# Expert blocks of 96 slots, bias products on four row groups, and fused activation limits in a mixture-of-experts layer

### What does this kernel compute?

```python
SEQ, D_MODEL, N_EXPERTS, TOP_K, D_FF_EXPERT = 512, 1024, 32, 4, 1024
logits = (h @ w_router + b_router)
top_val, top_idx = lax.top_k(logits, TOP_K)
gate = jax.nn.softmax(top_val, axis=-1)
def expert_block(xb, e):
    gu = xb @ w_gate_up[e] + b_gate_up[e]     # (tokens, 1024) @ (1024, 2048)
    g, lin = jnp.split(gu, 2, axis=-1)
    g = jnp.minimum(g, 7.0)
    lin = jnp.clip(lin, -7.0, 7.0)
    act = g * jax.nn.sigmoid(1.702 * g) * (lin + 1.0)
    return act @ w_down[e] + b_down[e]        # (tokens, 1024) @ (1024, 1024)
x = x + sum over the 4 chosen experts of gate * expert_block(h)
```

### What was edited?

An expert gets 96 slots in place of 128, so the table of slots has 6 blocks of 32 columns in place of 4. Tokens and activations are turned with 96 columns into operands that keep 128 columns, the last 32 filled with zeros by GpSimd. The biases are split early in the mixers by GpSimd and written to HBM, with 1 added to the biases of the up half; six small DMAs per expert bring their parts to partitions 0, 32, 64 and 96, and a bias product there has three rows. Four VectorE operations of the activation become three, placed between the tenth and the twelfth weight tile, and ScalarE's sigmoid reads the products before their limit. The first expert's activations are turned in the middle of the second expert's gate and up products. The diff, cut to its core:

```diff
--- before
+++ after
@@ sizes @@
-BLK = 128
-NBLK = SEQ // BLK
+BLK = 96
+NBLK = -(-SEQ // BLK)
 COLS = NBLK * E
@@ mixer's steps @@
-            if any(x in part for x in (("unit", "o0", 1, 0), ("unit", "o1", 0, 0))):
-                steps.append(("bias", sum(x[0] == "bias" for x in steps)))
@@ buffers @@
-        ebias = sb("ebias", [3 * E, 3 * FF], BF16, 198)
-        braw = sb("braw", [3 * E, 3 * FF], F32, 170)
-        pick = sb("pick", [3 * E, E * P], BF16, 146)
-        xg = sb("xg", [P, D], F32, 142)
+        raw_gu = sb("raw_gu", [P, 512], F32, 80)
+        raw_dn = sb("raw_dn", [2 * E, 512], F32, 82)
+        part_gu = sb("part_gu", [P, 3, 512], BF16, 84)
+        part_dn = sb("part_dn", [2 * E, 3, 512], BF16, 87)
+        b_gu = sb("b_gu", [P, 512], BF16, 198)
+        b_dn = sb("b_dn", [P, 512], BF16, 199)
+        xg = sb("xg", [BLK, D], F32, 142)
         xh = sb("xh", [P, KD, P], F32R, 158)
...
+        bgu_d = nc.dram_tensor("b_gate_up_parts", (4, E, 3, 512), BF16).ap()
+        bdn_d = nc.dram_tensor("b_down_parts", (2, E, 3, 512), BF16).ap()
+        SIG_LIMIT = 1.0 / (1.0 + math.exp(-ALPHA * LIMIT))
+        AHEAD = BUFS - 1
@@ experts_sync: the loads' queue @@
+            def load_gu_bias(e, done):
+                for n in range(4):
+                    sp_.dma_start(b_gu[32 * n:32 * n + 3, :], bgu_d[n, e]).then_inc(done, 16)
+
+            def load_dn_bias(e, done):
+                for n in range(2):
+                    sp_.dma_start(b_dn[32 * n:32 * n + 3, :], bdn_d[n, e]).then_inc(done, 16)
...
+                for n in range(PER):
                     load(e, n)
+                    if n == 0:
+                        sp_.wait_ge(e_used, 1 if isinstance(e, int) and e == 1 else e * PER - (DN - 1) - PER)
+                        load_gu_bias(e, bgu_in)
+                    if n == PER - 2:
+                        sp_.wait_ge(e_used, e * PER - (DN - 1))
+                        load_dn_bias(e - 1, bdn_in)
@@ routing_act @@
             def sig(e):
-                act.wait_ge(gm_done, e + 1)
-                act.activation(sg[:, :], gm[:, :], ACT.Sigmoid, scale=ALPHA).then_inc(sg_done, 1)
+                act.wait_ge(e_used, GU if isinstance(e, int) and e == 0 else e * PER + (GU - DN))
...
+                act.activation(sg[:, :].rearrange("p (b n) -> p b n", b=2), ps[0:BLK, 0:2, :], ACT.Sigmoid, scale=ALPHA).then_inc(sg_done, 1)
...
+                if isinstance(e, int) and e == 0:
+                    for n in range(EARLY, GU):
+                        hi_split(0, n)
+                        if n == BUFS - 1:
+                            x_hi(0)
+                    for n in range(AHEAD):
+                        hi_split(1, n)
+                    sig(0)
+                    x_hi(1)
+                    return
@@ routing_pe @@
             def turn_a(e):
...
                 for k in range(KD):
-                    mm = pe.transpose(ps[:, 6 + k // 4, (k % 4) * P:(k % 4 + 1) * P], ac[:, k * P:(k + 1) * P], ident[:, :])
+                    mm = pe.transpose(ps[:, 6 + k // 4, (k % 4) * BLK:(k % 4 + 1) * BLK], ac[:, k * P:(k + 1) * P], ident[0:BLK, 0:BLK])
                 mm.then_inc(a_turned, 1)
+
+            def gate_up_bias():
+
+                for n in range(4):
+                    pe.matmul(ps[:, n, :], onesb[32 * n:32 * n + 3, :], b_gu[32 * n:32 * n + 3, :], start=True, stop=False)
+
+            def down_bias():
+
+                for n in range(2):
+                    pe.matmul(ps[:, 4 + n, :], onesb[32 * n:32 * n + 3, :], b_dn[32 * n:32 * n + 3, :], start=True, stop=False)
 
             def run_gu(e):
                 if not (isinstance(e, int) and e == 0):
                     pe.wait_ge(gu_free, e * 2)
-                for n in range(4):
-                    pe.matmul(ps[:, n, :], pick[:, bass.ds(e * P, P)], ebias[:, 512 * n:512 * n + 512], start=True, stop=False)
+                pe.wait_ge(bgu_in, (e + 1) * 64)
+                gate_up_bias()
                 pe.wait_ge(x_split, e + 1)
                 for k in range(GU):
                     pe.wait_ge(w_lo, at(e, k) + 1)
...
                     mm.then_inc(e_used, 1)
+                    if isinstance(e, int) and e == 1 and k == GU - DN - 1:
+                        turn_a(0)
@@ body of routing_pe @@
                 turn_x(e + 1)
                 if not (isinstance(e, int) and e == 0):
                     run_dn(e - 1, e, GU)
-                turn_a(e)
+                    turn_a(e)
@@ routing_dve @@
-            def clamp_gate(e):
-
-                dve.wait_ge(e_used, e * PER + (GU - DN) if not (isinstance(e, int) and e == 0) else GU)
-                dve.tensor_scalar(gm[:, :].rearrange("p (b n) -> p b n", b=2), ps[:, 0:2, :], LIMIT, None, ALU.min).then_inc(gm_done, 1)
-
-            def clip_up(e):
-                dve.tensor_scalar(lc[:, :].rearrange("p (b n) -> p b n", b=2), ps[:, 2:4, :], -LIMIT, LIMIT, ALU.max, ALU.min).then_inc(gu_free, 2)
-                dve.wait_ge(gu_free, (e + 1) * 2)
-                dve.wait_ge(gm_done, e + 1)
-                dve.scalar_tensor_tensor(lc[:, :], lc[:, :], 1.0, gm[:, :], ALU.add, ALU.mult).then_inc(lin_done, 1)
-
-            def finish_act(e):
-                dve.wait_ge(lin_done, e + 1)
+            def activate(e):
+
+                dve.wait_ge(e_used, GU if isinstance(e, int) and e == 0 else e * PER + (GU - DN))
+                lc2 = lc[:, :].rearrange("p (b n) -> p b n", b=2)
+                dve.tensor_scalar(lc2, ps[0:BLK, 2:4, :], 1.0 - LIMIT, 1.0 + LIMIT, ALU.max, ALU.min).then_inc(gu_free, 1)
+                dve.wait_ge(gu_free, 2 * e + 1)
                 dve.wait_ge(sg_done, e + 1)
-                dve.tensor_tensor(ac[:, :], lc[:, :], sg[:, :], ALU.mult).then_inc(ac_done, 1)
+                dve.scalar_tensor_tensor(lc2, ps[0:BLK, 0:2, :], LIMIT, lc2, ALU.min, ALU.mult).then_inc(gu_free, 1)
+                dve.wait_ge(gu_free, 2 * e + 2)
...
+                dve.scalar_tensor_tensor(ac[:, :], sg[:, :], SIG_LIMIT, lc[:, :], ALU.min, ALU.mult).then_inc(ac_done, 1)
@@ routing_pool @@
-            after(pool.memset(pick[:, :], 1.0))
-            pick3 = pick[:, :].rearrange("p (e n) -> p e n", n=P)
-            for q in range(3):
-                part = pick3[q * E:(q + 1) * E]
-                i_ = pool.affine_select(out=part, in_=part, compare_op=ALU.is_equal, fill=0.0, base=0, pattern=[[-1, E], [0, P]],
-                                        channel_multiplier=1)
...
+            pool.wait_ge(logit_done, NT)
+            for part in (xh, xl, ah):
+                pool.memset(part[:, :, BLK:P].bitcast(F32), 0.0).then_inc(pads, 1)
@@ gpsimd, in the mixer @@
+            pool.wait_ge(unit_done, UNIT["mk", 1, 3])
+            for n in range(4):
+                pool.dma_start(raw_gu[n * E:(n + 1) * E, :], a["b_gate_up"][0][:, 512 * n:512 * n + 512]).then_inc(raw_in, 16)
+            for n in range(2):
+                pool.dma_start(raw_dn[n * E:(n + 1) * E, :], a["b_down"][0][:, 512 * n:512 * n + 512]).then_inc(raw_in, 16)
+            pool.wait_ge(raw_in, 16 * 6)
+            after(pool.tensor_scalar(raw_gu[2 * E:4 * E, :], raw_gu[2 * E:4 * E, :], 1.0, None, ALU.add))
+            for raw, part in ((raw_gu, part_gu), (raw_dn, part_dn)):
+                for q in range(3):
+                    after(pool.tensor_copy(part[:, q, :], raw[:, :]))
+                    if q < 2:
+                        after(pool.tensor_tensor(raw[:, :], raw[:, :], part[:, q, :], ALU.subtract))
+            pool.dma_start(bgu_d.rearrange("n e q f -> (n e) q f"), part_gu[:, :, :]).then_inc(parts_out, 16)
+            pool.dma_start(bdn_d.rearrange("n e q f -> (n e) q f"), part_dn[:, :, :]).then_inc(parts_out, 16)
...
             pool.wait_ge(gl_done, KD)
-            for q in range(3):
-                pool.dma_start(braw[q * E:(q + 1) * E, 0:2 * FF], a["b_gate_up"][0]).then_inc(braw_in, 16)
-                pool.dma_start(braw[q * E:(q + 1) * E, 2 * FF:3 * FF], a["b_down"][0]).then_inc(braw_in, 16)
...
-            raw, parts = braw[:, 2 * FF:3 * FF], ebias[:, 2 * FF:3 * FF]
-            for q in range(3):
-                mine = slice(q * E, (q + 1) * E)
-                for _ in range(q):
-                    after(pool.tensor_copy(parts[mine], raw[mine]))
-                    after(pool.tensor_tensor(raw[mine], raw[mine], parts[mine], ALU.subtract))
-                i_ = pool.tensor_copy(parts[mine], raw[mine])
...
```

More of the change, by code:

```diff
@@ L12 @@
+import math
 from contextlib import ExitStack
@@ L240, in build @@
         el = sb("el", [P, BUFS, 2048], F32R, 96)
-        ebias = sb("ebias", [3 * E, 3 * FF], BF16, 198)
-        braw = sb("braw", [3 * E, 3 * FF], F32, 170)
-        pick = sb("pick", [3 * E, E * P], BF16, 146)
-        xg = sb("xg", [P, D], F32, 142)
+        raw_gu = sb("raw_gu", [P, 512], F32, 80)
[5 more added lines that the diff above has]
+        xg = sb("xg", [BLK, D], F32, 142)
         xh = sb("xh", [P, KD, P], F32R, 158)
         xl = sb("xl", [P, KD, P], F32R, 162)
```

(121 more changed lines are left out.)

73 lines of the change are left out of this document (34 added, 39 removed).

### What does the profiler show before the change?

How to read it: one execution, slowest core, us unless ns; L and a number is a source line. 1 busy time by engine, 2 the same in 40 slices (tenths; PEclk the granted TensorE clock), 3 DMA queues, 4 the chain that set the end, 5 groups by cost and what they waited for, 6 DMA issues and landing times.

```text
span 1811.1 us, 22113 instructions
## 1 busy us (share of the span) xinstructions
PE 1716.9 (95%) x7858; PEld 1389.0 (77%) x7858; DVE 1409.8 (78%) x1127; ACT 1089.9 (60%) x965; POOL 224.2 (12%) x187
## 2 busy tenths in 40 slices
PE   6999999999997689999999999999999999999995
PEld 5777766667885578888888888888888888888884
DVE  5672543344449769999999999999999999999994
ACT  6543233461231357777777777777777777777772
POOL 2000000000017001112111111211121112111110
PEclk9999999999998889999999999999999999999998
DMA  7223211103252459999999999999999999999993
GB/s 244 94 91 95 70 47 47 47 24 116 93 160 101 162 225 351 384 374 364 380 390 363 369 373 386 355 378 381 374 369 382 378 371 360 387 386 363 365 379 117
DMA packets 105799, 484.25 MB, mean 267 GB/s; under 512 B 10784, under 2 KB 10784, under 8 KB 72864
## 3 DMA queue, kind: packets, MB, share of 16 engines
q1 hardware_dynamic: 93712, 449.87, 63.4%
q0 software_dynamic: 10752, 29.13, 7.6%
q10 hardware_dynamic: 1296, 4.72, 0.7%
HBM read 471.09 MB, written 23.59 MB: 273 GB/s over the span
## 4 chain that ended last, share of the span: by engine, by line
PE 88%; DVE 7%; ACT 3%; issue 1%; POOL 0%; ACTq 0%; DVEq 0%; POOLq 0%
PE ps L666 39%; PE ps L682 19%; PE ps L1144 18%; PE ps L653 2%; PE ps L660 2%; PE ps L646 1%; PE ps L1193 1%; PE ps L1205 1%; PE ps L1216 1%; PE ps L675 1%; DVE braw L1378 1%; DVE wl L1271 1%; PE ps L1155 1%; DVE el L738 0%; PE ps L1164 0%
## 5 line engine op out<-in xcount | busy, mean ns | idle before, releaser
L738 DVE TENSOR_TENSOR el<-ring,eh 128x2048 fp32r<-128x2048 f32 x384 | 862.4, 2285 | 78.6 <-ACT eh L502 76.6
L502 ACT ACTIVATE eh<-ring 128x2048 fp32r<-128x2048 f32 x384 | 730.0, 1920 | 197.4 <-PE ps L666 146.9
L666 PE MATMUL ps<-eh,xh 128*128 128x512 f32 x1024 | 282.5, 398 | 4.1 <-DVE xl L802 4.1
L666 PE MATMUL ps<-el,xh 128*128 128x512 f32 x1024 | 274.8, 390 | 0.0
L666 PE MATMUL ps<-eh,xl 128*128 128x512 f32 x1024 | 274.8, 390 | 0.0
L666 PEld LDWEIGHTS ps<-eh,xh 128*128 128x128 f32 x1024 | 193.7, 189 | 47.7 <-DVE xl L802 4.6
L666 PEld LDWEIGHTS ps<-el,xh 128*128 128x128 f32 x1024 | 193.1, 189 | 40.5
L666 PEld LDWEIGHTS ps<-eh,xl 128*128 128x128 f32 x1024 | 192.8, 188 | 40.2
L682 PE MATMUL ps<-eh,ah 128*128 128x512 f32 x512 | 164.9, 403 | 0.0
L1271 DVE TENSOR_TENSOR wl<-ring,wh 128x2048 fp32r<-128x2048 f32 x40 | 91.6, 2290 | 87.8 <-ACT wh L1001 87.8
L1144 PE MATMUL ps<-hh,wh 128*128 128x512 f32 x384 | 158.8, 414 | 0.0
(11 more groups left out here) (270 smaller groups left out, 2016.9 us busy)
## 6 DMA issues: line engine op xcount, KB each, us to landing
ring<-in_w_gate_up_dram SPq DMA_DIRECT2D x256, 1024.0 KB, 8.9
ring<-in_w_down_dram SPq DMA_DIRECT2D x128, 1024.0 KB, 8.7
ring<-in_w_in_dram SPq DMA_DIRECT2D x26, 1024.0 KB, 5.1
ring<-in_w_mem_kv_dram SPq DMA_DIRECT2D x4, 1024.0 KB, 6.9
ring<-in_w_o_dram SPq DMA_DIRECT2D x4, 1024.0 KB, 5.1
acc_scratch<-x ACTq DMA_DIRECT2D x5, 512.0 KB, 5.5
xm<-in_x_dram SPq DMA_DIRECT2D x4, 512.0 KB, 10.8
ring<-in_w_br_sb_dram SPq DMA_DIRECT2D x2, 1024.0 KB, 4.9
```

The source lines that it names most:

```text
L502: act.activation(eh[:, n % BUFS, :], ring[:, n % SLOTS, :], ACT.Copy).then_inc(w_hi, 1)
L666: mm = pe.matmul(ps[:, n, :], x_[:, k, :], w_[:, k % BUFS, 512 * n:512 * n + 512], start=False, stop=(k == GU - 1 and z_ == 2))
L738: dve.tensor_tensor(el[:, n % BUFS, :], ring[:, n % SLOTS, :], eh[:, n % BUFS, :].bitcast(F32), ALU.subtract).then_inc(w_lo, 1)
```

### How long did it take before?

| what | value |
|---|---|
| median of 3 runs | 1819.05 us (1818.69 to 1819.73) |
| profiled execution, its own time | 1812.82 us |
| span of its profile | 1811.1 us |
| TensorE busy | 1716.9 us (95%) |
| VectorE busy | 1409.8 us (78%) |
| ScalarE busy | 1089.9 us (60%) |
| chain that ended last, by engine | TensorE 88%, VectorE 7%, ScalarE 3% |
| VectorE's split of a bias part, on the chain | 562.45 to 569.05 us |
| first product of the first expert | 634.49 us |
| one expert in the loop, 703.99 to 739.74 us | 35.75 us |
| stretch 1100 to 1245 us: TensorE busy, VectorE busy, DMA share | 145.00, 136.34 of 145 us, 0.98 to 1.00 |

### What was predicted before the run?

The prediction took TensorE to bound the expert loop, with the DMA engines close behind. It summed 35 (loop) + 5 (second expert's start) + 12 (before the loop) - 3 (slot tables) = 49 us to 1770 us, range 1754 to 1794 us.

### What happened to the run time?

The kernel now needs 1.5% less time.

The kernel after takes 1792.68 us (median of 4 runs, 1785.26 to 1793.72) against 1818.87 us before: 26.2 us less, ratio 0.9848, 95% interval 0.9821 to 0.9876. The prediction's range of 1754 to 1794 us held the time by 1.3 us; its point of 1770 us was 22.7 us too low.

What follows compares the result with a forecast made beforehand.

Steps and rivals of the forecast that it cites:

- 35 forecast: Expert loop: about 40 us gained over 31 experts at 1.3 us each, less 5 us for the DMA engines.
- 5 forecast: From the first expert's products to the second's start: about 5 us should pass instead of 9.7, 5 us gained.
- the turns scale with their columns: Expert loop: turning 96 instead of 128 columns, twice per expert, gives back 0.22 us of 0.87 us each.
- The bias products, run side by side on separate row groups, give back 0.85 us per expert: Expert loop: six bias products, 0.86 and 0.43 us, should take about 0.22 us each time, giving back about 0.85 us.
- the 5 us taken off for the DMA engines: Expert loop: DMA engines have only about 1 us to spare per expert, so 5 us come off the gain.
- The 34.4 us that the prediction's terms left to TensorE: Expert loop: TensorE's time per expert after 1.3 us is given back from 35.75 us.
- Before the loop 12 us are gained: Before the loop: VectorE loses a 6.6 us bias split and small operations are no longer stretched, counted as 12 us.
- 3 us are given back: Before the loop: slot tables growing from 128 to 192 columns cost 3 us.
- the 3.69 us that the prediction names: Before the loop: one small operation of 3.69 us that looks stretched by GpSimd's bias work beside it.
- No expert draws more than 96 tokens: Whole expert loop: an expert over 96 tokens, held unlikely, would run five more passes, time about 7200 us.

### Why was the prediction right in direction and 23 us too low?

The main cause of the gain of 26.2 us is the expert loop: TensorE bounds it, and one expert went from 35.75 to 35.06 us, 20.5 us from the third expert to the end. 0.42 us of the 0.69 us per expert are the two turns, and the rest the bias products. Another 8.4 us come from the end of the mixers, where with the biases' splits also the late making of their 0/1 matrix is gone, during which GpSimd held up VectorE; the entry from the first to the second expert gives nothing. Against the prediction 14.5 us are missing in the loop (35 forecast, 20.5 measured) and 6.6 us at that entry (5 forecast, 1.6 lost); the part before the loop missed by 0.5 us.

**TensorE bounds the loop, and the turns scale with their columns.** Right. The turns, TensorE's transposes of the tokens and of the activations, went from 0.87 to 0.66 us each; with 128 slots put back alone they took 0.87 us again and the kernel 1804.56 us, 11.9 us more than the changed kernel.

**The bias products, run side by side on separate row groups, give back 0.85 us per expert.** This term of the sum failed, and it is the largest miss: they gave 0.24 us. The four products and the two did run side by side (0.33 and 0.32 us instead of 0.86 and 0.43), but not in 0.22 us; and the first weight load for the whole array behind them stood still for 0.23 us, twice per expert, which made the following large products 0.19 and 0.20 us longer. With bias products over the whole array these were back at 21.78 and 10.90 us, and the expert took 35.30 us. So the row groups are worth 35.30 - 35.06 = 0.24 us per expert, 7.3 us in the loop. Of the 0.6 us per expert that did not come, 0.4 us stand behind the products, which the prediction had priced alone, and 0.2 us in the products themselves. Times 31 experts that is 19 us. The loop missed by 14.5 us only, because the 5 us taken off for the DMA engines were not needed. The Trainium skill, "TensorEngine Tiling (Array Packing)", section "Key Properties", states that changing the tiling mode drains TensorE; by that rule a whole-array product behind row-tiled ones has to wait. The trace agrees, with 0.23 us idle before the weight load. That a drain is the mechanism is the page's word; the runs show where the time goes and that it leaves with the row groups.

**The DMA engines are close behind, and 5 us go to them.** They are close (a DMA share of 1.01 in the changed kernel), but took nothing here: TensorE did not wait for tiles in the changed kernel. With the bias products left out altogether, TensorE's own work was 34.09 us per expert, the loads held it to about 34.5 us, and the kernel took 1776.10 us. The 34.4 us that the prediction's terms left to TensorE would have met this bound. The 5 us were for a case that did not come about, and that they made up for a part of the bias term's miss is luck: without them the point would have been 1765 us.

**From the first to the second expert 5 us are gained.** Wrong in sign: the third expert starts 1.6 us later relative to the first. From the first expert's last large product to the second expert's first one some 10 us passed as before, where about 5 were forecast. The prediction counted VectorE's operations and not the place where they stand. VectorE and ScalarE first split three tiles of the second expert, and the third waited for a load issued at 652.85 us that landed 7.05 us later; the activation began at 664.16 us. With it placed behind one tile alone, it began at 658.86 us, right behind the last product, 4.7 us passed between the products, and the kernel took 1787.53 us, 5.2 us less. The forecast 5 us were there, and the tiles taken ahead spent them. After this idle time TensorE also ran its next 48 products in 13.63 us, where the 48 after them took 10.92 us; its granted clock was 0.50, the lower level of 1.2 GHz, from 664 to 672 us, 0.74 in the next 4 us and then 1.00. Before the change, where it took up its work at 665.28 us with the turns and the bias products, it was 0.52 from 664 to 668 us, 0.63 in the next 4 us and then 1.00, and it ran 96 products in 22.83 us. TensorE had stood idle for 7.0 us before its bias products and for 1.6 us behind them (5.2 us in all before the change). The products at the lower clock took 1.7 us more than before, and that is the loss at this entry.

**Before the loop 12 us are gained, by a bias split of 6.6 us off VectorE's chain and by small operations no longer stretched, and 3 us are given back.** Right in size, 8.4 + 0.1 us measured, but partly by luck. The end of the mixers gave 8.4 us, and the first two norms 3.0 us (5.42 us before, 2.39 after); with 128 slots put back the routing was 3.6 us shorter, which is what the wider slot tables cost. The split of 6.6 us was worth little by itself: TensorE's last mixer product started at 573.29 us and would have started some 1 us earlier without it. The stretched operations were worth far more than the 3.69 us that the prediction names: two of them took 3.32 and 3.68 us instead of 0.16, and together with the norms they are 9.7 us. What GpSimd did beside them was the making of the 0/1 pick matrix and not the splits, which were over. But the splits had pushed it there: with the splits alone taken away from the kernel before, the matrix was made 24 us earlier, the same operations took 0.16 us, and the stretch to the first norm became 8.4 us shorter.

**No expert draws more than 96 tokens.** So it was: a second pass over the 32 experts would have added some 1100 us (32 times 35.06), and the time shows none.

### What carries over to other kernels?

Price a short burst of row-tiled products together with the first whole-array product behind it: here four side by side saved 0.53 us and the return to the whole array took 0.19 us of it back, and for a burst of two it took 0.20 us back of 0.11 us saved. When work is moved across an idle gap, ask what the instructions placed ahead of it wait for: three tiles of prefetch put a load on the critical path. When two engines' work overlaps, look at what a removed piece had delayed: here the splits mattered less than the work of GpSimd that they pushed beside VectorE's small operations. And measure how far the next bound is: here it stands about 0.5 us per expert below the changed kernel.

### What did the runs show of the hardware?

- Two row-tiled products of 512 columns take as long as four, 0.32 and 0.33 us, where each alone on the whole array takes about 0.215 us (0.86 / 4). A weight load for the whole array behind them is 0.23 us late, and behind bias products on the whole array it is not.
- GpSimd's affine select held up VectorE. Its three parts ran from 573.40 us, 3.83 us each with short gaps, and two VectorE operations on two elements ended with the first and the second of them: one at 577.25 us after 3.32 us, one at 581.16 us after 3.68 us, where each takes 0.16 us in the changed kernel. The Trainium skill, "SBUF — State Buffer", section "SBUF: two separate sides", states that the two engines share a pair of ports, that a VectorE instruction with two inputs in SBUF needs it against a GpSimd instruction that reads SBUF, and that whoever comes second is blocked for the whole instruction. The ends of these operations agree with that.
- The granted clock differed between executions of the same code and moved the time as much as a third of what the whole change brought: four executions of the changed kernel took 1785.26 us at a mean clock of 0.979 and 1791.92 to 1793.72 us at 0.974. In the profiled executions of the kernels before and after, the stretch from 240 to 400 us had 0.96 and 0.91, and 6.2 us of lag arose from 237 to 417 us. Profiles of two kernels are best compared stretch by stretch.
